# Third norm and router taken per token between the products of the output projection, first expert's rows by one-hot product

**Trace summary.** One profiled execution on the slowest core, in us unless ns is written; L12 is line 12 of the kernel. 1 busy time (PEld: TensorE's weight loads), 2 busy tenths in 40 slices (PEclk: granted clock), 3 DMA queues, 4 the chain that ended last, 5 costly groups with the idle time before them and its releaser, 6 DMA issues.

```text
span 1628.7 us, 26975 instructions
## 1 busy us (share of the span) xinstructions
PE 1542.1 (95%) x11804; PEld 1259.8 (77%) x11804; DVE 1082.5 (66%) x1010; ACT 839.6 (52%) x794; POOL 96.9 (6%) x149
## 2 busy tenths in 40 slices
PE   6999989999899989999889999999999999999991
PEld 6998989999857779996667777777777777777771
DVE  5684445444354645312269899898989989898983
ACT  4443344433231423214157777777777777777771
POOL 2600000000000021124000000000000000000001
PEclk9998999999989999979879999999999999999996
DMA  8542455545334120014089999999999999999963
GB/s 265 151 145 68 136 180 156 161 136 160 79 106 146 60 54 4 20 22 130 27 293 382 404 381 402 376 378 364 386 373 368 382 377 381 369 382 368 378 244 99
DMA packets 238287, 378.35 MB, mean 232 GB/s; under 512 B 27385, under 2 KB 141289, under 8 KB 226610
## 3 DMA queue, kind: packets, MB, share of 16 engines
q1 hardware_dynamic: 232370, 367.19, 64.5%
q0 software_dynamic: 2000, 6.04, 1.3%
q10 hardware_dynamic: 3792, 3.30, 0.7%
HBM read 368.34 MB, written 8.17 MB: 231 GB/s over the span
## 4 chain that ended last, share of the span: by engine, by line
PE 92%; DVE 5%; DMA 1%; issue 1%; ACT 1%; POOL 0%; ACTq 0%; POOLq 0%; DVEq 0%; SPq 0%
PE bank L2150 45%; PE bank L1564 23%; PE bank L1678 6%; PE bank L1825 2%; PE bank L2072 1%; PE bank L1810 1%; PE bank L2081 1%; PE bank L2159 1%; PE bank L1617 1%; PE bank L1614 1%; DVE arena L370 1%; PE bank L2021 1%; PE bank L2091 0%; PE bank L1701 0%; PE bank L347 0%
## 5 line engine op out<-in xcount | busy, mean ns | idle before, releaser
L1418 DVE TENSOR_TENSOR wL<-ering,wH 128x2048 fp32r<-128x2048 f32 x264 | 604.2, 2291 | 78.5 <-ACT wH L974 75.3
L974 ACT ACTIVATE wH<-ering 128x2048 fp32r<-128x2048 f32 x264 | 505.9, 1917 | 148.7 <-PE bank L2150 148.5
L2150 PE MATMUL bank<-wH,xgH 128*96 128x512 f32 (+1 forms) x768 | 290.1, 378 | 1.2 <-DVE xgL L1425 1.2
L2150 PE MATMUL bank<-wH,xgL 128*96 128x512 f32 (+1 forms) x768 | 287.0, 374 | 0.0
L2150 PE MATMUL bank<-wL,xgH 128*96 128x512 f32 (+1 forms) x768 | 286.7, 373 | 0.0
L2150 PEld LDWEIGHTS bank<-wH,xgL 128*96 128x96 f32 x768 | 124.2, 162 | 43.9
L2150 PEld LDWEIGHTS bank<-wH,xgH 128*96 128x96 f32 x768 | 124.4, 162 | 43.5 <-DVE xgL L1425 1.5
L2150 PEld LDWEIGHTS bank<-wL,xgH 128*96 128x96 f32 x768 | 124.5, 162 | 41.6
L2150 PE MATMUL bank<-wH,hH 128*96 128x512 f32 x352 | 139.3, 396 | 0.0
L2150 PE MATMUL bank<-wH,hL 128*96 128x512 f32 x352 | 138.3, 393 | 0.0
L2150 PE MATMUL bank<-wL,hH 128*96 128x512 f32 x352 | 137.9, 392 | 0.0
(11 more groups left out here) (362 smaller groups left out, 2413.6 us busy)
## 6 DMA issues: line engine op xcount, KB each, us to landing
ering<-m_w_gate SPq DMA_DIRECT2D x88, 1024.0 KB, 7.2
ering<-m_w_up SPq DMA_DIRECT2D x88, 1024.0 KB, 7.9
ering<-m_w_down SPq DMA_DIRECT2D x88, 1024.0 KB, 7.3
arena<-a_w_in SPq DMA_DIRECT2D x16, 1024.0 KB, 5.6
arena<-b_w_rkv SPq DMA_DIRECT2D x12, 1024.0 KB, 5.3
fring<-f_w_gate SPq DMA_DIRECT2D x11, 1024.0 KB, 5.3
fring<-f_w_up SPq DMA_DIRECT2D x11, 1024.0 KB, 5.5
fring<-f_w_down SPq DMA_DIRECT2D x16, 704.0 KB, 4.7
```

Of the source, the lines that this page charges most:

```text
L974: s_.activation(wH[:, g % HRING, :], ering[:, g % MRING, :], ACT.Copy).then_inc(S["e_hi"], 1)
L1418: v.tensor_tensor(wL[:, g % HRING, :], ering[:, g % MRING, :], wH[:, g % HRING, :].bitcast(F32), ALU.subtract).then_inc(S["e_lo"], 1)
L2150: mm = t.matmul(dst, lhs[l], rhs[r], start=(start and m == 0), stop=(stop and m == 2), skip_group_check=True)
```

**Starting point.**

| | value |
|---|---|
| time, median of 3 | 1625.59 us (1624.54 to 1629.44) |
| profiled execution, its own time | 1630.41 us |
| its span in the trace | 1628.7 us, mean granted clock 0.968 |
| TensorE busy | 1542.1 us (95%) |
| VectorE, ScalarE busy | 1082.5 us (66%), 839.6 us (52%) |
| 799 to 839 us: TensorE, VectorE, ScalarE busy | 26.58, 22.75, 12.59 of 40 us, clock 0.66, DMA 143 GB/s |
| 1100 to 1600 us: TensorE, VectorE, ScalarE busy | 495.45, 442.26, 360.41 of 500 us, clock 1.00, DMA 357 GB/s |

**Reference program.**

```python
def _rmsnorm(x, g):
    xf = x.astype(jnp.float32)
    y = xf * lax.rsqrt(jnp.mean(xf * xf, axis=-1, keepdims=True) + RMS_EPS)
    return (y * g.astype(jnp.float32)).astype(x.dtype)

def _moe(h, router, wg, wu, wd):
    xt = h.reshape(-1, D_MODEL)
    logits = (xt @ router).astype(jnp.float32)
    top_v, top_i = lax.top_k(logits, TOP_K)          # 2 of 8
    top_w = jax.nn.softmax(top_v, axis=-1)
    gates = jnp.sum(jax.nn.one_hot(top_i, N_EXPERTS) * top_w[..., None], axis=1)
    y = jnp.zeros_like(xt)
    for e in range(N_EXPERTS):
        y = y + gates[:, e:e + 1] * _swiglu(xt, wg[e], wu[e], wd[e])

# in _trunk, second layer
x = x + (y * g) @ w_out                              # end of the mixer
h = _rmsnorm(x, norm_ffn_g[1])
x = x + _moe(h, m_router, m_w_gate, m_w_up, m_w_down)
```

**Patch.** The rows of x are transposed chunk by chunk, and the router's products taken on the unscaled x, between the products of the second half of the output projection; the norm's weight is first multiplied into the router. VectorE copies the rows to `xtk`, ScalarE squares them with a sum over each token, and the reciprocal root scales the logits. The logits, eight rows of 288 columns, are transposed to tokens. Expert 0's rows come from 24 products of `xtk` with the one-hot matrix of slots, in which the entries carry the reciprocal root; the norm's weight is applied as they leave PSUM, with eight operations an expert on ScalarE and eight on VectorE. For the other experts ScalarE scales the token rows after pieces 3, 8 and 13 of expert 0, GpSimd's queue stores them and the gathers read them as before. Token weights and combine indices move from before the experts to piece 20. Weight pieces are loaded and converted earlier, in another order of ring slots. Two runs of products whose result isn't used, 28 and 10, are put before the positions and before the one-hot products.

```diff
...
-        h3T = tokens(B[8])
+        ESLOT = (4, 5, 6, 7, 2, 3, 0, 1)
+        PARTS = ((0, 4), (4, 7), (7, 8))
...
-            sp.wait_ge(S["wo_ready"], DC)
             sp.wait_ge(S["yg_ready"], DC)
             sp.wait_ge(S["q_out"], 16 * DC)
...
+                    if main(rd) and g in (4, 6, 7):
+                        sp.wait_ge(S["wo_ready"], {4: 4, 6: 6, 7: DC}[g])
                     expert_load(sp, rd, g)
...
-            for i, (t0, n) in enumerate(TILES):
-                sp.wait_ge(S["h_act"], i + 1)
-                sp.wait_ge(S["h_dve"], i + 1)
-                sp.dma_start(Dh[t0:t0 + n, :], hrow[0:n, i, :]).then_inc(S["hrow_out"], 16)
...
+            pool.wait_ge(S["q_out"], 16 * DC)
+            for i, (t0, n) in enumerate(TILES):
+                pool.wait_ge(S["e_it"], 1)
+                pool.wait_ge(S["h_act"], 5 + i)
+                pool.dma_start(Dh[t0:t0 + n, :], hrows_[i][0:n, :]).then_inc(S["hrow_out"], 16)
             pool.wait_ge(S["hrow_out"], 48)
...
-            norm_act(3, tokens(B[9]))
-            for n in range(0, 6, 2):
...
-                s_.activation(hrow[0:rows, i, 512 * q:512 * q + 512], banks[2 + n % 4][0:rows, :], ACT.Copy) \
-                    .then_inc(S["h_act"], 1)
-            act.wait_ge(S["r_e"], 3)
-            for i, (_, n) in enumerate(TILES):
-                s_.activation(wts[0:n, i, 1:2], wts[0:n, i, 0:1], ACT.Exp).then_inc(S["r_exp"], 1)
...
+            s_.activation(xrms[:, 2, 0:1], xsum[:, 2, 0:1], ACT.Sqrt)
...
+            def x_squares(p):
+                lo, hi = [P * c for c in PARTS[p]]
+                if p < 2:
+                    act.wait_ge(S["xtk_dve"], p + 1)
+                else:
+                    act.wait_ge(S["h_tr"], 3)
+                for i, (_, n) in enumerate(TILES):
+                    src = xtk[0:n, i, lo:hi] if p < 2 else banks[i][0:n, 0:P]
+                    sq = s_.activation(hrow[0:n, i, lo:hi], src, ACT.Square, accum_out=xsum[0:n, p, i:i + 1])
+                sq.then_inc(S["h_act"], 1)
...
-                    s_.activation(xgH[:, 4 * j:4 * j + 4, CAP * (e % 2):CAP * (e % 2) + CAP],
-                                  banks[2 + j][:, 0:4 * CAP].rearrange("p (c s) -> p c s", c=4),
-                                  ACT.Copy).then_inc(S["e_xga"], 1)
+                    for c in range(4):
+                        cp = s_.activation(xgH[:, 4 * j + c, CAP * (e % 2):CAP * (e % 2) + CAP],
+                                           banks[2 + j][:, CAP * c:CAP * c + CAP], ACT.Copy,
+                                           scale=vcol("norm_ffn_g", DC + 4 * j + c))
+                    cp.then_inc(S["e_xga"], 1)
...
-                s_.activation(xtk[0:rows, i, 512 * q:512 * q + 512], banks[4 + n % 4][0:rows, :], ACT.Copy) \
-                    .then_inc(S["h_act"], 1)
+            e_w_high(0, 0)
+            x_squares(0)
+            e_w_high(0, 1)
+            e_w_high(0, 2)
+            x_squares(1)
+            x_squares(2)
+            act.wait_ge(S["norm_sum"], 3)
+            s_.activation(xrms[:, 1, :], xrms[:, 0, :], ACT.Sqrt, bias=eps[:, 0:1], scale=1.0 / D).then_inc(S["rms_ready"], 1)
+            for i, (_, n) in enumerate(TILES):
+                cp = s_.activation(xtk[0:n, i, 896:1024], banks[i][0:n, 0:P], ACT.Copy)
+            cp.then_inc(S["h_act"], 1)
+            act.wait_ge(S["r_e"], 3)
+            for i, (_, n) in enumerate(TILES):
+                s_.activation(wts[0:n, i, 1:2], wts[0:n, i, 0:1], ACT.Exp).then_inc(S["r_exp"], 1)
+            for c in range(DC):
+                act.wait_ge(S["e_xtr"], c // 4 + 1)
+                s_.activation(xgH[:, c, 0:CAP], banks[2 + c // 4][:, CAP * (c % 4):CAP * (c % 4) + CAP], ACT.Copy,
...
+            def token_rows(i):
+                n = TILES[i][1]
+                act.wait_ge(S["zero_out"], 16)
+                act.wait_ge(S["rinv_ready"], 3)
...
                         e_w_high(rd, g + 2)
+                    if main(rd) and g in (3, 8, 13):
...
+            dve.wait_ge(S["rows_in"], 64)
+            v.tensor_tensor(router, router, bc(vec[:, col["norm_ffn_g"] + DC:col["norm_ffn_g"] + 2 * DC], 2, [P, DC, E_]),
+                            ALU.mult).then_inc(S["x_scaled"], 1)
+            def x_add(c):
                 dve.wait_ge(S["wo_ready"], c + 1)
                 v.tensor_tensor(xT[:, c, :], banks[(c + 4) % 8][:, 0:T], xT[:, c, :], ALU.add).then_inc(S["xt_ready"], 1)
-            norm_dve(3, col["norm_ffn_g"] + 8, tokens(B[8]))
...
+            def x_rows(p):
+                lo, hi = [P * c for c in PARTS[p]]
+                dve.wait_ge(S["h_tr"], p + 1)
+                dve.wait_ge(S["st_out"], 16)
+                for i, (_, n) in enumerate(TILES):
+                    cp = v.tensor_copy(xtk[0:n, i, lo:hi], banks[4 + i][0:n, 0:hi - lo])
+                cp.then_inc(S["xtk_dve"], 1)
...
+                x_add(c)
+            e_w_low(0, 0)
+            x_add(4)
+            x_rows(0)
+            x_add(5)
+            x_add(6)
+            x_rows(1)
+            x_add(7)
             chain = [DC]
...
+            dve.wait_ge(S["h_act"], 2)
+            link(v.tensor_tensor(xrms[:, 0, :], xsum[:, 0, :], xsum[:, 1, :], ALU.add))
+            dve.wait_ge(S["r_logit"], 1)
+            link(v.tensor_copy(lgT, banks[7][0:E_, 0:T]))
+            dve.wait_ge(S["h_act"], 3)
+            v.tensor_tensor(xrms[:, 0, :], xrms[:, 0, :], xsum[:, 2, :], ALU.add).then_inc(S["norm_sum"], 1)
+            dve.wait_ge(S["rms_ready"], 3)
+            v.reciprocal(xrms[:, 2, :], xrms[:, 1, :]).then_inc(S["rinv_ready"], 1)
+            dve.wait_ge(S["rinv_ready"], 3)
...
-                link(v.tensor_copy(logit[0:n, i, 0:8], banks[i // 2][0:n, 8 * i:8 * i + 8]))
+                dve.wait_ge(S["r_logit"], 2)
+                link(v.tensor_scalar(logit[0:n, i, 0:8], banks[7][0:n, 8 * i:8 * i + 8], xrms[0:n, 2, i:i + 1], None, ALU.mult))
...
+            dve.wait_ge(S["r_sel"], 3)
+            link(v.tensor_tensor(chosen0, chosen[:, :, 0], xrms[:, 2, :], ALU.mult))
...
                 for i, (_, n) in enumerate(TILES):
+                    weight = chosen0[0:n, i:i + 1] if main(rd) and e == 0 else chosen[0:n, i, e:e + 1]
...
                     o = CAP * (e % 2)
-                    v.tensor_tensor(xgL[:, 4 * j:4 * j + 4, o:o + CAP],
-                                    banks[2 + j][:, 0:4 * CAP].rearrange("p (c s) -> p c s", c=4),
-                                    xgH[:, 4 * j:4 * j + 4, o:o + CAP].bitcast(F32), ALU.subtract).then_inc(S["e_xgd"], 1)
+                    for c in range(4 * j, 4 * j + 4):
+                        low = v.scalar_tensor_tensor(out=xgL[:, c, o:o + CAP], in0=banks[2 + j][:, CAP * (c % 4):CAP * (c % 4) + CAP],
+                                                     scalar=vcol("norm_ffn_g", DC + c), in1=xgH[:, c, o:o + CAP].bitcast(F32),
+                                                     op0=ALU.mult, op1=ALU.subtract)
+                    low.then_inc(S["e_xgd"], 1)
...
+            e_w_low(0, 1)
+            for c in range(DC):
+                dve.wait_ge(S["e_xga"], c - c % 4 + 4)
+                low = v.scalar_tensor_tensor(out=xgL[:, c, 0:CAP], in0=banks[2 + c // 4][:, CAP * (c % 4):CAP * (c % 4) + CAP],
+                                             scalar=vcol("norm_ffn_g", DC + c), in1=xgH[:, c, 0:CAP].bitcast(F32),
+                                             op0=ALU.mult, op1=ALU.subtract)
+                if c % 4 == 3:
+                    low.then_inc(S["e_xgd"], 1)
+            e_w_low(0, 2)
+            def token_weights():
+                for i, (_, n) in enumerate(TILES):
+                    dve.wait_ge(S["r_exp"], 3)
+                    link(v.tensor_scalar(wts[0:n, i, 2:3], wts[0:n, i, 1:2], 1.0, None, ALU.add))
+                    link(v.reciprocal(wts[0:n, i, 3:4], wts[0:n, i, 2:3]))
+                    link(v.tensor_tensor(wts[0:n, i, 4:5], wts[0:n, i, 1:2], wts[0:n, i, 3:4], ALU.mult))
+                    for k in range(2):
+                        link(v.scalar_tensor_tensor(out=psel[0:n, i, k, :], in0=exp_i[0:n, :], scalar=topf[0:n, i, k:k + 1],
+                                                    in1=place[0:n, i, 0:8], op0=ALU.is_equal, op1=ALU.mult,
+                                                    accum_out=pk[0:n, i, k:k + 1]))
...
-                e_w_low(rd, 1)
-                e_x_low(rd, 0)
...
+                    if main(rd) and g == 20:
+                        token_weights()
+                        c_index(rd)
...
                                       start=(k_ == 0), stop=(k_ == DC - 1))
                         if k_ == DC - 1:
                             mm.then_inc(S["wo_ready"], 1)
+            def x_parts(c):
+                pe.wait_ge(S["xt_ready"], 3 * DC + max(c + 1, 4))
+                if c == 4:
+                    pe.wait_ge(S["xtk_dve"], 1)
+                for i, (t0, n) in enumerate(TILES):
+                    o = 0 if c == 7 else P * (c % 4)
```

(179 more changed lines are left out.)

38 lines of the change are left out of this document (16 added, 22 removed).

**Effect.** About level: a run takes 0.29% less time than it did.

The changed kernel takes 1620.34 us (median of 20, 1618.71 to 1627.42) against 1624.83 us (median of 20, 1622.35 to 1632.23) before, timed together: a ratio of 0.9971, 95% interval 0.9960 to 0.9981, which by the ratio is 4.7 us less. The prediction was 1612.5 us with a range of 1606 to 1618; the direction held and the size did not.

The account below looks back on a forecast made before the run. TensorE was taken as the bound in the experts, after about 40.5 us without projection work ahead of them. The terms -13.9 (earlier start), -1.4 (clock) and +2 (given back) sum to -13.3 us: 1612.5 us, range 1606 to 1618.

Parts of the forecast that it names:

- the one-hot products: Last step before the first expert product: 24 products at 0.2 us each, 4.8 us.
- the token weights and indices: At piece 20 of expert 0: 4 us on VectorE, of which about 2 us becomes a TensorE wait.
- a clock that holds: At the first expert products: 0.39 us each in place of 0.63 to 0.74, worth about 1.4 us.
- The line ahead of the experts: Between output projection and experts: norm, router, transposes and gather leave; first expert product at 825.4, 13.9 us earlier.
- The transposes and router products: Inside the output projection: 21 transposes at 0.22 us and seven router products at 0.49 lengthen it by 8.1 us.
- The last chunk with its norm: After the projection: last add, last chunk, its squares, root and reciprocal take 3.4 us.
- The filler products: Before the positions: 28 fillers, 6.1 us, cover the choice and set the time; ten over the slots, 2.2 us.
- What was named as the way to be slower: At expert changes: small operations and row scalings overrun, 2.5 us seven times, 4 more in expert 0; about 1632 us.
- The split copies of expert rows: At each of seven experts: eight small operations for two on both engines, which should stay inside the slack.
- some 762 us: In the experts: TensorE is the bound, 264 pieces at 2.9 us each, over VectorE's 2.29 us for each residual.

**Why the time fell by a third of what was forecast.**

The main cause is two losses. The one-hot products that fetch expert 0's rows took 9.65 us where 4.8 had been forecast, and the clock fell under them; with only their order changed, the time from the projection's second half to the last expert product fell by 5.2 us. And the token weights and indices, put behind weight piece 20 of expert 0, cost 4.6 us where 2 had been forecast.

What was measured, 1620.34 us against 1624.83 (ratio 0.9971, 0.9960 to 0.9981), is a gain of 10.2 us ahead of the experts, of which 4.6 us were given back at one point inside expert 0 and about 0.5 us over the rest, so 5.1 us in the traces. The forecast was a gain of 13.9 us ahead of the experts, 1.4 us more from a clock that holds, and 2 us given back: 13.3 us in sum. The 8.2 us between them are 3.7 ahead of the experts, 1.4 for the clock, 2.6 in expert 0 and 0.5 behind it.

**The line ahead of the experts: right in kind.** The forecast said that norm, router, transposes and the gather of expert 0 leave the line behind the projection. They do: from the start of the projection's second half to the first expert product the trace has 45.9 us for 56.1. The transposes and router products between the projection's products cost 7.6 us where 8.1 was forecast: the second half ended at 804.5, after 23.2 us, where 23.8 had been worked out. This was near by luck, since two prices missed in opposite ways: three transposes of a chunk took about 0.48 us where 0.66 was forecast, and a router product 0.58 us where 0.49 was. The last chunk with its norm took 2.5 us more to the first filler, where 3.4 had been. The filler products, whose result isn't used, set the time before the positions, as said (they ended at 813.4, their successors' input was there at 812.1). All terms but the one-hot products together came out 1.1 us shorter than forecast, so of the 4.85 us by which these were too long, 3.7 show in the gain.

**The one-hot products: the step that failed first.** They were put at 0.2 us each, 4.8 us, and took 9.65 us. The price came from the transposes of the kernel before, 24 in 5.38 us. These are one record each (x24) and ran at a granted clock of 0.50, as the stretch of that trace around them shows:

```profile
826.80:832.00 5.20, 5.20 (x25) 4.28 (x24) 4.26 (x25) 1.83 (x4) 1.00 (x1) 0.50 1.05 385
```

A one-hot product is two records, 0.11 us apart at full clock, so 0.2 us was near its price without any change of height by luck: twice the records at twice the clock. Two things were missing. The order goes through the tiles inside each chunk, so weights of 128 rows and of 32 rows alternate, and each change costs nearly 0.1 us twice (the next two starts 0.20 to 0.21 and 0.19 us apart where they are otherwise 0.11); a chunk, three products, takes 1.0 us at full clock. And under the last six products the granted clock was 0.50, where a chunk took 1.77 us. As an estimate from the starts of the records, of the 9.65 us the records without changes are 5.4, the 15 changes 2.5, and the clock 1.7. With only the order changed, so that the 32-row products stand together, the 24 products took 5.99 us and the kernel 1612.24 us, against 1624.22 for the kernel before timed with it (ratio 0.9919, 0.9895 to 0.9942). The Trainium skill, in TensorEngine Tiling (Array Packing), under Key Properties, says that a change of the tiling mode, not merely of the tile, drains TensorE. Under Available Configurations the same page of the Trainium skill lists 32 rows as another configuration than 128. The trace agrees in this: the extra time stands at the changes alone, and records of 32 rows that follow one another start 0.11 us apart like the others. Whether what is lost there is a drain or a weight load that isn't hidden, no run here tells apart.

**The clock: the step that failed second.** TensorE's clock was forecast to hold at its full 2.4 GHz into the experts, worth 1.4 us. It held through the fillers, at 1.00 from the projection on, and then fell to 0.50, the 1.2 GHz level, at 823.4 for 6.8 us, during the one-hot products with their alternating weights, and the first expert products took 0.63 to 0.74 us again. With the order changed the clock stayed at 1.00, and the expert products took 0.39 us from the second on. TensorE's matmul side was as busy by the profile in both (whose ends of matmuls are modelled), but its weight loads filled 5.55 of 5.93 us where they had filled 4.71 of 5.75. So it went in the two other kernels that kept the fillers: with the order as it was and only the token weights moved, the clock fell for 6.8 us as well, and with both changed it stayed up. So it is shown, with one execution of each of four kernels, that the clock falls with the alternating order and not with the grouped one. Why is not shown: the grouped products are both denser and sooner done (5.99 us for 9.65), and these two were not varied apart. The fillers are worth what they cost: without the 28 and the 10 the clock was 0.50 from the choice to the first expert products, the one-hot products took 14.21 us, and the kernel 1626.14 us (ratio 0.9996, 0.9983 to 1.0010), no faster than before the change.

**What expert 0 gives back: right place, size too small.** The forecast put 2 us on the token weights and indices at piece 20. VectorE spends 4.1 us on them between two residuals (888.62 to 892.72), the residual of the piece that TensorE needs next ends at 895.0, and TensorE waits 2.88 us:

```profile
887.70 1.09 DVE L1562 TENSOR_TENSOR hS<-bank,sgE 96x512 f32<-96x512 f32 x1
888.62 0.16 DVE L1534 TENSOR_SCALAR emem<-emem 128x1 f32<-128x1 f32 x1
...
892.64 0.17 DVE L1511 TENSOR_SCALAR emem<-emem 128x6 int32<-128x6 f32 x1
892.72 2.29 DVE L1420 TENSOR_TENSOR wL<-ering,wH 128x2048 fp32r<-128x2048 f32 x1
```

The forecast had let VectorE be 1.7 us ahead of need; 4.1 us of work and 2.88 us of wait leave about 1.2, as an estimate. It had not counted the 1.09 us product of gate and up values in front of the burst, though that this made the difference was not tested. And it had left out that such a wait costs the clock too: the eight products after it took 0.53 to 0.74 us in place of 0.39, 1.6 us more (32.9 for 31.3). Wait and clock make the 4.6 us. With that work taken off piece 20 and put, a tile at a time, behind pieces 24, 30, 57 and 63, TensorE waited for nothing in the experts, and the kernel took 1614.27 us (ratio 0.9939, 0.9919 to 0.9959). Measured from the projection's second half to the last expert product, the move brought 4.6 us with the one-hot products in their old order, 0.9 of it by a later fall of the clock there, and 4.5 us with them grouped.

**What was named as the way to be slower did not come.** The split copies of expert rows, eight operations for two on each engine, were said to overrun at each of seven changes in the worst case. Experts 1 to 6 take 94.3 to 94.8 us each, from first product to first product, with and without them, and the row scalings after pieces 3, 8 and 13 bring no wait of TensorE. (The forecast had the experts at some 762 us; from first to last product they took 755.8 us before and 760.9 after. No term of its sum hangs on this.)

**The sum, closed.** With both changes, the one-hot products grouped and the token weights spread, the kernel took 1609.52 us (ratio 0.9905, 0.9883 to 0.9926), 15 us below the kernel before, and from the projection's second half to the last expert product 797.1 us against 806.8 for the change and 811.9 before. So the main cause of the small gain is settled: of the stage's possible 14.8 us, 5.2 went into the order of the one-hot products and the clock that it cost, and 4.6 into one burst on VectorE. Each was measured twice, alone and on top of the other (5.2 and 5.1, 4.6 and 4.5). This kernel's gain ahead of the experts is 13.9 us, just as forecast, but by errors that cancel: its one-hot products are still 1.2 us over the 4.8, and the other terms 1.1 us under.

**What to carry to other kernels.**

Work moved off a serial stretch into a pipelined one is free only up to the slack of the step where it lands: count the whole burst with what stands in front of it, and cut it into parts that each fit, here 1.1 us at a time for 4.1 us at once. Price small products by their weight heights as well as their columns, and keep products of one height together; take a price from rows at the same clock and with the same number of records. A short wait of TensorE, or a change in the order of its products, cost here a second time in the clock of what follows, so a forecast of a wait should add it.

**What the runs showed of the hardware.**

- A change between weights of 128 rows and of 32 rows made the next two records start 0.19 to 0.21 us apart where they otherwise start 0.11 us apart, in float32 with 96 moving columns; with the changes cut from 15 to 3 the same 24 products took 5.99 us, all at full clock, for 9.65 us.
- The granted clock fell to 0.50 where TensorE's matmul rows, whose ends are modelled, show no idle time: at 823.4, some 16 us after its last wait, during the alternating one-hot products; with only the token weights moved it fell so again, 6.8 us behind their start. That had not been expected, since in the kernel before the three falls between the projection and the experts, at 804.8, 825.2 and 835.5, each lay inside a wait, of 6.1, 1.6 and 4.4 us. With the products grouped by height it did not fall, in two kernels.
- A single wait of 2.88 us behind 65 us of expert products was followed by eight products of 0.53 to 0.74 us in place of 0.39, so it cost about 4.6 us and not 2.9. The same wait and fall stand in the kernel with only the order changed and in the one without fillers; both are gone where the token weights are moved.
- At a granted clock of 0.50 a chunk of three one-hot products took 1.77 us, at 1.00 it took 1.00 us.
